# The first two feed-forward tiles computed by split products of the unscaled input, instead of by fp32 matmuls

### Which function is being tuned?

```python
def rmsnorm(x, g):
    return x * lax.rsqrt(jnp.mean(x * x, axis=-1, keepdims=True) + EPS) * g

def swiglu(h, w_gate, w_up, w_down):
    return (jax.nn.silu(h @ w_gate) * (h @ w_up)) @ w_down

x = x + 0.5 * swiglu(rmsnorm(x, g_ffn1), w1_gate, w1_up, w1_down)   # D_MODEL 1024, D_FF 2816
h = rmsnorm(x, g_mix)
z = h @ w_in
# mLSTM branch, attention branch, merge, then a second half-step of SwiGLU
```

### What was edited?

Tiles 0 and 1 are computed like the others, and the pairs and the seven constant matmuls are left out. `Bt` now holds the input times its gain without the norm's factor, so the splits of `t` don't wait for the norm; they are made chunk by chunk for P1, P5 and P6. The sums of squares are taken per token by matmuls against one column of ones (`token_sums`), the factors are spread to all partitions by a matmul with the identity (`spread_factors`), and VectorE multiplies them onto gate and up in every tile: eight more operations per tile. The weights of tiles 0 and 1 arrive as ordinary slabs, the first of them between chunks 1 and 2 of x, and pass through the ring. The orders of ScalarE and VectorE in the opening are new.

```diff
-WARM = 7
...
-BLOCKS = [("down", 0, b) for b in range(4)] + [("up", f, p) for f in (2, 3) for p in range(7)]
-for it_ in range(1, FFN_ITERS - 1):
+BLOCKS = [("up", f_, p) for f_ in range(2) for p in range(7)]
+for it_ in range(FFN_ITERS - 1):
...
-            for j in range(2):
-                for i in range(4):
-                    if j == 0:
-                        sp_.dma_start(x[:, 0, 2 * i:2 * i + 2], xT[0, :, 2 * i:2 * i + 2]).then_inc(x_first[i], 16)
-                    by_half = lambda w: w.rearrange("p (a k) -> p a k", a=2)[:, :, 2 * P * i:2 * P * (i + 1)]
-                    sp_.dma_start(by_half(w_first[j][:]), by_half(ffn1[j])).then_inc(first_in[4 * j + i], 16)
-            sp_.dma_start(x[:, 1], xT[1]).then_inc(x_in[1], 16)
-            sp_.dma_start(x[:, 2], xT[2]).then_inc(x_in[2], 16)
-            down_slab(0)
-            up_slab(2)
-            sp_.wait_ge(blk_ready, AT["down", 0, 3] + 1)
-            up_slab(3)
-            for it in range(1, LAST_IT + 1):
+            for i in range(4):
+                sp_.dma_start(x[:, 0, 2 * i:2 * i + 2], xT[0, :, 2 * i:2 * i + 2]).then_inc(x_first[i], 16)
+            for c in range(1, NC):
+                for i in range(2):
+                    ks = slice(KT // 2 * i, KT // 2 * (i + 1))
+                    sp_.dma_start(x[:, c, ks], xT[c, :, ks]).then_inc(x_in[c][i], 16)
+                if c == 1:
+                    sp_.dma_start(raw[:, 0, 0:BLK], ffn1[0, :, 0:BLK]).then_inc(first_in, 16)
+                    sp_.dma_start(raw[:, 0, BLK:TILE16], ffn1[0, :, BLK:TILE16]).then_inc(raw_in[0], 16)
+            up_slab(1)
+            for it in range(LAST_IT + 1):
...
+            def token_sums(c):
+                if c > 0:
+                    pe.wait_ge(std_ready, c)
+                pe.wait_ge(*((halves_squared, 2) if c == 0 else (halves_added, 2 * c)))
+                slices = KT // 2 if c == 0 else KT // 4
+                for j, o in enumerate(TOKENS_AT):
                     for i in range(2):
-                        mm = pe.matmul(out, ones, sq8[:, m, i], start=(i == 0), stop=(i == 1))
-                else:
-                    pe.wait_ge(sq_added, 7 * (m - 2))
-                    mm = pe.matmul(out, ones, ssum[:, m % 2], start=True, stop=True)
+                        for k in range(slices):
+                            mm = pe.matmul(ps[:, 7, j:j + 1], sq4[:, (2 * c + i) % 3, k, o:o + P], ones[:, 0:1],
+                                           start=(i == k == 0), stop=(i == 1 and k == slices - 1))
                 mm.then_inc(sum_full, 1)
+            def spread_factors(c):
+                pe.wait_ge(rstd_ready, c + 1)
+                if c > 0:
+                    pe.wait_ge(factors_out, c)
+                for j, o in enumerate(TOKENS_AT):
+                    mm = pe.matmul(ps[:, 6, o:o + P], token_rstd[:, c, j:j + 1].to_broadcast([P, P]), ident, start=True, stop=True)
+                mm.then_inc(factors_full, 1)
...
-            def pair(q, sum_of=None, sum_at=3):
...
-            for _ in range(WARM):
-                pe.matmul(bank(6, 2 * P), ones, con[:, 0:2 * P], start=True, stop=True)
-            pair(0)
-            pair(1, 0)
-            pair(2, 1)
-            pair(3, 2)
-            pair(4)
-            pair(5)
-            down(0, 0, 24)
-            for f in (2, 3):
-                for p in range(7):
-                    product(f, p)
-            for it in range(1, LAST_IT):
+            token_sums(0)
+            pe.wait_ge(xg_ready, 2 * KT)
+            product(0, P1)
+            spread_factors(0)
+            token_sums(1)
+            product(0, P5)
+            product(0, P6)
+            spread_factors(1)
+            token_sums(2)
+            product(0, P2)
+            spread_factors(2)
+            for p in (P7, P3, P4):
+                product(0, p)
+            for p in range(7):
+                product(1, p)
+            for it in range(LAST_IT):
...
+            def token_root(c):
+                act.wait_ge(sum_full, c + 1)
+                act.activation(token_rstd[:, c], ps[:, 7, 0:3], ACT.Sqrt, bias=eps, scale=1.0 / D).then_inc(std_ready, 1)
+            def factors_in(c):
+                act.wait_ge(factors_full, c + 1)
+                for h in range(2):
+                    ins = act.activation(factors[h][:, :, cols_of(c)], ps[:, 6, 2 * QW * h:2 * QW * (h + 1)].rearrange("p (i t) -> p i t", i=2),
+                                         ACT.Copy)
+                ins.then_inc(factors_out, 1)
+            def scaled(m, k0=0, k1=KT):
+                for k in range(k0, k1):
+                    act.wait_ge(x_first[k // 2] if m == 0 else x_in[m][k // 4], 16)
+                    act.activation(Bt[:, k // 4, :, k % 4, cols_of(m)], x[:, m, k, :].rearrange("p (i t) -> p i t", i=QUARTERS), ACT.Copy,
+                                   scale=con[:, C_G + k:C_G + k + 1]).then_inc(xg_ready, 1)
...
+            def first_high(c):
+                act.wait_ge(xg_ready, 8 * c + 4)
+                for h in range(2):
+                    act.activation(t_at(P1, h)[0][:, :, cols_of(c)], Bt[:, 0, 2 * h, :, cols_of(c)], ACT.Copy).then_inc(first_split, 1)
+            def total_high(p, c):
+                i = {P5: 0, P6: 2}[p]
+                act.wait_ge(t_summed, SUMMED[p, c])
+                act.activation(t_pairs[:, i:i + 2, 0, :, cols_of(c)], t_total(p, c), ACT.Copy).then_inc(total_split, 1)
...
-            scaled(0)
+            scaled(0, 0, 4)
+            first_high(0)
+            scaled(0, 4, 8)
+            total_high(P5, 0)
             squares_of_half(0, 0)
+            total_high(P6, 0)
             squares_of_half(0, 1)
-            scaled(1)
+            scaled(1, 0, 4)
+            first_high(1)
+            scaled(1, 4, 8)
             squares_of_half(1, 0)
+            total_high(P5, 1)
+            block_high(0)
+            scaled(2, 0, 4)
+            first_high(2)
+            total_high(P6, 1)
+            scaled(2, 4, 8)
+            token_root(0)
+            total_high(P5, 2)
             squares_of_half(1, 1)
-            root(0)
-            pair(0)
-            scaled(2)
+            total_high(P6, 2)
+            block_high(1)
+            t_high(P2, 0)
+            t_high(P2, 1)
             squares_of_half(2, 0)
+            factors_in(0)
+            after_product(0, P1)
+            block_high(2)
+            token_root(1)
             squares_of_half(2, 1)
-            pair(1)
-            root(1)
-            for n in range(RING_SLOTS):
-                block_high(n)
-            pair(2)
-            root(2)
-            pair(3)
-            t_high(P1, 0)
-            t_high(P1, 1)
-            pair(4)
-            t_high(P5, 0)
-            t_high(P5, 1)
-            pair(5)
-            for p in (P7, P6, P2):
-                t_high(p, 0)
-                t_high(p, 1)
+            block_high(3)
+            factors_in(1)
+            t_high(P7, 0)
+            t_high(P7, 1)
+            token_root(2)
+            block_high(4)
+            t_high(P3, 0)
+            t_high(P3, 1)
+            factors_in(2)
+            t_high(P4, 0)
+            t_high(P4, 1)
...
+            def token_invert(c):
+                dve.wait_ge(std_ready, c + 1)
+                dve.reciprocal(token_rstd[:, c], token_rstd[:, c]).then_inc(rstd_ready, 1)
...
-            def factored(c):
...
+                dve.wait_ge(in_bank, 6 * f + h + 1)
+                if f > 0:
                     dve.wait_ge(*mul_at(f - 1, h, 0))
-                tt(gS[:, h, 0], bank_c(f, h), aS[:, h], ALU.add).then_inc(g0_done, 1)
+                else:
+                    dve.wait_ge(factors_out, NC)
+                tt(gS[:, h, 0], bank_c(f, h), factors[h][:, 0], ALU.mult).then_inc(g0_done, 1)
+            def scale_silu_zero(f, h):
+                dve.wait_ge(*silu_at(f, h, 0))
+                tt(gS[:, h, 0], gS[:, h, 0], factors[h][:, 0], ALU.mult).then_inc(scaled_again, 1)
...
+            def scale_up_one(f, h):
+                dve.wait_ge(in_bank, 6 * f + h + 3)
+                tt(bank_c(f, h), bank_c(f, h), factors[h][:, 1], ALU.mult).then_inc(scaled_again, 1)
...
+            def scale_gate_one(f, h):
+                dve.wait_ge(in_bank, 6 * f + h + 5)
+                if f > 0:
                     dve.wait_ge(*mul_at(f - 1, h, 1))
-                tt(gS[:, h, 1], bank_b(f, h), vS[:, h], ALU.add).then_inc(g1_done, 1)
+                tt(gS[:, h, 1], bank_b(f, h), factors[h][:, 1], ALU.mult).then_inc(g1_done, 1)
...
                 elif p == P2:
                     gate_zero(f, 0)
                     gate_zero(f, 1)
+                    scale_gate_zero(f, 0)
+                    scale_gate_zero(f, 1)
                 elif p == P7:
                     with_seven(f, 0)
                     with_seven(f, 1)
+                    scale_up_one(f, 0)
+                    scale_up_one(f, 1)
                 elif p == P3:
                     gate_one(f, 0)
                     gate_one(f, 1)
```

(210 more changed lines are left out.)

132 lines of the change are left out of this document (36 added, 96 removed).

### What did one profiled run look like?

How to read it: one execution, slowest core, us unless ns; L and a number is a source line. 1 busy time by engine, 2 the same in 40 slices (tenths; PEclk the granted TensorE clock), 3 DMA queues, 4 the chain that set the end, 5 groups by cost and what they waited for, 6 DMA issues and landing times.

```text
span 1187.4 us, 20990 instructions; the slowest of 8 cores (1181.4 to 1187.4 us)
## 1 busy us (share of the span) xinstructions
PE 1158.9 (98%) x8657; PEld 1109.6 (93%) x8657; DVE 530.4 (45%) x1091; ACT 352.1 (30%) x745; POOL 431.0 (36%) x323
## 2 busy tenths in 40 slices
PE   8799899999999999999999999999999999999997
PEld 5469899999999999999999999999988998799997
DVE  0679544444545444544444447930654222532211
ACT  4543323232232314131313236414123421320011
POOL 0236746455554545454546458621131000000000
PEclk9899999999999999999999999999999999999999
DMA  9010111101120110101212112222026883278864
GB/s 263 27 36 1 71 37 54 55 37 71 36 72 36 63 45 37 72 36 36 72 36 72 37 57 88 76 67 72 1 72 202 269 273 111 102 265 284 285 237 170
DMA packets 22109, 116.81 MB, mean 98 GB/s; under 512 B 2648, under 2 KB 7128, under 8 KB 9216
## 3 DMA queue, kind: packets, MB, share of 16 engines
q1 hardware_dynamic: 22016, 115.49, 29.2%
HBM read 112.03 MB, written 1.73 MB: 96 GB/s over the span
## 4 chain that ended last, share of the span: by engine, by line
PE 86%; DVE 6%; ACT 3%; DMA 3%; SPq 1%; issue 1%; DVEq 0%; ACTq 0%
PE ps L887 20%; PE ps L889 19%; PE ps L888 19%; PE ps L1122 16%; PE ps L1056 2%; PE ps L1058 2%; PE ps L1057 2%; DMA x<-xT 1%; DVE t_lo L1812 1%; DMA raw<-mixw 1%; PE ps L1161 1%; DVE Bt L1806 1%; DMA own_w<-ownw 1%; DVE rstd L1775 1%; ACT xg L1457 1%
## 5 line engine op out<-in xcount | busy, mean ns | idle before, releaser
L887 PE MATMUL ps<-t_hi,r_hi 128*128 128x258 f32 x1120 | 317.3, 283 | 3.0 <-DVE aS L1900 3.0
L888 PE MATMUL ps<-t_lo,r_hi 128*128 128x258 f32 x1120 | 316.8, 283 | 0.0
L889 PE MATMUL ps<-t_hi,r_lo 128*128 128x258 f32 x1120 | 316.5, 283 | 0.0
L825 POOL TENSOR_TENSOR r_lo<-raw,r_hi 128x512 fp32r<-128x512 f32 x124 | 164.2, 1325 | 234.3 <-ACT r_hi L1495 234.3
L887 PEld LDWEIGHTS ps<-t_hi,r_hi 128*128 128x128 f32 x1120 | 212.6, 190 | 3.2 <-issue 3.2
L888 PEld LDWEIGHTS ps<-t_lo,r_hi 128*128 128x128 f32 x1120 | 212.6, 190 | 0.0
L889 PEld LDWEIGHTS ps<-t_hi,r_lo 128*128 128x128 f32 x1120 | 212.2, 189 | 0.0
L1883 DVE SCALAR_TENSOR_TENSOR x<-ps,x 128x344 f32<-128x344 f32 x264 | 134.7, 515 | 138.3 <-PE ps L889 138.3
L887 PE MATMUL ps<-act_hi,r_hi 128*128 128x344 f32 x528 | 170.5, 323 | 4.4 <-DVE x L1883 4.1
L889 PE MATMUL ps<-act_hi,r_lo 128*128 128x344 f32 x528 | 170.2, 322 | 0.0
L888 PE MATMUL ps<-act_lo,r_hi 128*128 128x344 f32 x528 | 169.1, 320 | 0.0
(11 more groups left out here) (318 smaller groups left out, 1790.4 us busy)
## 6 DMA issues: line engine op xcount, KB each, us to landing
own_w<-ownw SPq DMA_DIRECT2D x55, 1024.0 KB, 6.2
raw<-ffn SPq DMA_DIRECT2D x31, 1024.0 KB, 5.8
raw<-mixw SPq DMA_DIRECT2D x9, 1024.0 KB, 6.3
x<-xT SPq DMA_DIRECT2D x2, 1376.0 KB, 14.7
w_first<-ffn SPq DMA_DIRECT2D x8, 256.0 KB, 9.3
x<-xT SPq DMA_DIRECT2D x4, 344.0 KB, 8.3
kc<-kc_in SPq DMA_DIRECT2D x1, 1152.0 KB, 13.3
vc<-vc_in SPq DMA_DIRECT2D x1, 1152.0 KB, 17.9
```

Source lines behind the costliest of these rows:

```text
L825: pool.tensor_tensor(flat_block(r_lo, n), source_of(n), flat_block(r_hi, n).bitcast(F32), ALU.subtract).then_inc(blk_ready, 1)
L887: pe.matmul(out, w_hi, x_hi, start=start, stop=False)
L888: pe.matmul(out, w_hi, x_lo, start=False, stop=False)
L889: return pe.matmul(out, w_lo, x_hi, start=False, stop=stop)
```

### How fast was the old version?

| | us |
|---|---|
| time, median of 3 runs | 1191.76 (1191.16 to 1194.73) |
| the profiled execution's own time | 1189.22 |
| span of its slowest core | 1187.4 (cores 1181.4 to 1187.4) |
| PE busy | 1158.9 (98% of the span) |
| DVE busy | 530.4 (45%) |
| POOL busy | 431.0 (36%) |
| ACT busy | 352.1 (30%) |

### Faster or slower?

Slower: a run takes 1.2% more time than it did.

The changed kernel took 1208.35 us (median of four runs; 1205.98 to 1208.54 in three of them) against 1191.59 us, a ratio of 1.0121 with a 95% interval of 1.0105 to 1.0137: slower by 1.2%, where 8 us less were forecast. The fourth run took 1276.86 us: now and then, whatever the kernel, the cores of a die run at a lower clock and take longer, and such disturbed runs are left out of the ratios here. The profiled execution took 1208.15 us.

The account below looks back on a forecast made before the run. TensorE was taken to bound the stretch to the end of tile 2: a gain of 9 us there, less 1 to 2 us for added VectorE operations, net 8 us off, 1184 us, range 1175 to 1193.

Parts of the forecast that it names:

- the term for what the added multiplications give back: In every tile, eight added VectorE operations of 0.43 us each; 1 to 2 us given back in all.
- they about fill the slack: Four added operations between P3 and the last `act_lo` (ended near 135.1); P5 of the next tile needs its half near 136.
- The other side: The four added operations overrun the slack by 0.6 us in each of 20 tiles: 12 us, time 1196; slower had 0.10.
- The gain of 9 us in the opening: From the start to the end of tile 2: 124.5 us, against 133.24 before.
- the start of the first product (P1) at 28 us: Opening: x and the first slab land at 25 us; behind scaling, splitting and subtracting P1 starts at about 28.
- tile 0 was put at 34 us: Opening: the chain through ScalarE, VectorE and GpSimd feeds a product each 4 to 6 us; tile 0 ends at 62.
- the 22.3 of the forecast: Down(0), between tile 1 (ending at 82) and tile 2, estimated at 22.3 us.
- 62, 20, 22.3 and 20: End of tile 0, then tile 1, down(0) and tile 2 in us, put together as 124.5 for tile 2's end.
- the 25 us of tile 2 before: Tile 2 in the kernel before, 108.15 to about 133.24 us, said to be long because the splits of `t` are late.

Follow-up runs that it names:

- the short last tile: The changed kernel with four of the eight multiplications by the norm's factor left out in tile 21 alone: 1188.13 us, ratio to before 0.9955.

### Why was the prediction wrong?

The prediction was 1184 us, faster by 8; measured was 1208.35 against 1191.59.

**The main cause of the slowdown was not in it: a TensorE pause of 2.3 us behind the last tile, after which a pair of cores or more runs at 0.81 of the clock for about 160 us.** Those cores took 1204 to 1206 us where the other six took 1181 to 1187, and the slowest core is the metric. With the pause shortened to 0.2 us by leaving four multiplications out of the last tile the kernel took 1188.13 us; with the pause filled with twelve repeated matmuls and everything else as it was, 1189.94; the changed kernel beside them took 1206.59. A pause of 6 us put into the kernel before made its cores fall in the same place and cost it 2.1%, the pause itself included.

**The step that failed there is the term for what the added multiplications give back.** The prediction put four of them, at 0.43 us each, between P3 and the last `act_lo` of a tile, where "they about fill the slack", and took 1 to 2 us in all. The slack was reckoned for a tile that is followed by another tile, and there it held: from one down product to the next it took 63.04 us before and 63.06 after. Behind the last tile there is no P1 to cover the tail. Two of the four operations, those from SBUF to SBUF, were also dearer there: 1.07 and 1.50 us instead of 0.42, on the core that fell. In the 20 tiles where GpSimd is idle during them none took over 0.43 us, on any core. Had they cost 0.42 us in the last tile too, the pause would have been some 0.8 us instead of 2.54, an estimate from these rows. The lost 2.1 us are little more than the 1 to 2 us that were taken, but idle time was priced at its own length: the fall of the clock behind it, 15 to 20 us on the cores that had it, was put at nothing. The other side was put as an overrun of 0.6 us in each of 20 tiles, 1196 us, and that didn't happen: no tile but the last overran.

**The gain of 9 us in the opening was mis-sized: 1.4 us of it arrived on the slowest core, 1.1 us in the mean of the eight.** Saving TensorE's time by split products was right, and the start of the first product (P1) at 28 us came out at 28.3. But tile 0 was put at 34 us, ending at 62, because the splits and weight blocks that the other engines make would feed a product only each 4 to 6 us. It took 39.5 us and ended at 67.8 on the slowest core. TensorE waited for the other engines in only 4.5 of these 39.5 us. The rest was its own work. Seven products take 20.0 us at full clock. Left out of the sum was the new work between them: the sums of squares as two groups of 12 tiny matmuls (3.00 and 2.74 us) and the spreading of the factors (0.83, 0.83 and 0.94 us), 8.3 us in all, nearly three products' worth. Left out too was the clock, which is about the 6.7 us that remain: P1 took 5 us and not 2.86, and three later stretches, 10 us together, ran at half the clock, the lower of the two levels (1.2 GHz; the profile has 0.86 of full for 28 to 40 us and 0.83 for 50 to 70). Tile 1 then took 20.8 us (forecast 20). Down(0) took 22.8; the 22.3 of the forecast came from no row. In sum down(1) started at 157.5 us on the slowest core where it had been 158.9. With three quarters of the sums of chunks 1 and 2 left out, tile 0 took 35.4 us, near the forecast 34, and down(1) came 3.4 us earlier in the mean, though part of that was clock. How long tile 0 would take by the chain of the other engines alone, no run shows.

Two smaller slips: 62, 20, 22.3 and 20 add up to 124.3 and not 124.5. And the 25 us of tile 2 before were put down to late splits, while its trace shows a wait of 3.0 us for a sum on VectorE (`aS`) and 3.4 us at half the clock.

**What the change is worth without the pause is 1 to 3 us.** On their chip the two kernels without the pause beat the kernel before by 0.45% and 0.42% (1188.13 and 1189.94 us against 1193.65). But there every core of the kernel before had a fall to 0.81 in its opening (mean clocks of 0.968 to 0.973; the trace of the kernel with the pause of 6 us, on that chip, shows where), which none of the changed kernels had. On another chip, where only some cores of the kernel before had it, those took 1189.2 us in the mean and the others 1184.1. With no fall on either side the cores took 1184.0 us in the mean before (its profiled execution), 1183.2 with the short last tile and 1184.3 with the filled pause; and three runs of the kernel before without any fall took 1189.2 to 1191.3 us by the slowest core, on the other chip. So most of the 0.4% is that fall, and the split tiles themselves gave 1 to 3 us of the 8. Why the changed kernels don't fall in the opening was not tested.

**What stays open.** A pause of 2 us in the kernel before led to a fall in two of ten runs, a like pause in the changed kernel in ten of ten. One thing that could tell them apart is how closely the cores restart: the three pairs that fell in the two profiled executions of the changed kernel restarted 0.14, 0.22 and 0.33 us apart, four of the five that didn't fall 2.4 to 3.0 us apart. But one pair 0.09 us apart kept its clock, in the kernel before with a pause of 6 us the pair that fell restarted 1.4 us apart and one 0.7 us apart didn't fall, and each core's times count from its own start. No kernel was run to test this.

### What carries over to other kernels?

Look for the places where a chain that is covered in the steady part is not: behind the last tile of a block the next work starts at once, and each operation added to the tail of a tile shows there in full. When all cores run dense matmuls, don't price an idle stretch of TensorE of 2 us at 2 us; compare clock and span core by core first, and if a pair has fallen, fill or shorten the pause ahead of the fall. Compare with a kernel before whose cores had no fall either, or its fall is booked as a gain. Count TensorE's small matmuls too: twelve fp32 matmuls with one column each (24 records) took 2.7 to 3.0 us, as long as a whole product of 24 matmuls with 258 columns (2.86).

### What did the runs show of the hardware?

- A granted clock of 0.81 came to both cores of a pair (0/1, 2/3, 4/5, 6/7), in some runs to two or three pairs at once, and left the other cores at 1.00. It began 4.6 to 10.5 us behind the end of the pause, held for 159 to 163 us (728.5 to 887 us in the changed kernel, 738.5 to 901.5 behind the pause of 6 us) under unbroken load, and then ended by itself. It cost such a core 15 to 20 us: TensorE did 223 matmuls in 40 us instead of 252.
- On the chips of the experiments the kernel before had such a fall in its opening as well, on some or all pairs, from 13 to 16 us on until 173 to 177:

```profile
20.00:40.00 20.00, 20.00 (x58) 12.59 (x57) 7.28 (x7) 9.85 (x17) 0.00 (x0) 0.81 0.56 197
```

  This is core 6 in the kernel before with the pause of 2 us. In the kernel before it cost some 5 us (on one chip cores at 1186 to 1194 us instead of 1180 to 1190). Part of the loss is taken up by waits: from 8 to 160 us TensorE was busy 146.7 us on core 6 and 136.6 on core 5, which didn't fall. None of the undisturbed runs of the changed kernel or its variants had a fall in the opening.
- A VectorE multiplication of 258 columns took 0.43 us with an operand in PSUM, and 0.42 us from SBUF to SBUF while GpSimd was idle (40 of 44 on each core of the changed kernel). Overlapping with work of GpSimd the same operation took 0.44 to 1.51 us (the other four).
